# Four tokens moved from the even to the odd core, the recurrent units' second bank released by its copy, output rows padded, the last two chunks in three pieces

**Profiler page.** How to read it: one execution, slowest core, us unless ns; L and a number is a source line. 1 busy time by engine, 2 the same in 40 slices (tenths; PEclk the granted TensorE clock), 3 DMA queues, 4 the chain that set the end, 5 groups by cost and what they waited for, 6 DMA issues and landing times.

```text
span 2250.4 us, 37777 instructions; the slowest of 8 cores (2234.1 to 2250.4 us)
## 1 busy us (share of the span) xinstructions
PE 2085.2 (93%) x14906; PEld 1129.6 (50%) x15200; DVE 972.9 (43%) x1998; ACT 769.2 (34%) x1091; POOL 138.1 (6%) x265
## 2 busy tenths in 40 slices
PE   1359999999999999999999999999999999999995
PEld 0234445455555555555555555555555555555554
DVE  0527997511111112165776664200057766561004
ACT  2328995310000001355455544201144444441001
POOL 0000100000000000000000000000000000000000
PEclk8569999999999999999999999999999999999998
DMA  9987997355565656888998777877677999769973
GB/s 231 189 140 122 145 151 137 74 98 100 113 110 96 110 97 137 177 218 155 183 194 137 124 133 129 171 131 132 123 138 157 168 168 157 136 126 203 181 127 104
DMA packets 60983, 321.89 MB, mean 143 GB/s; under 512 B 7040, under 2 KB 11648, under 8 KB 28800
## 3 DMA queue, kind: packets, MB, share of 16 engines
q0 software_dynamic: 37584, 262.68, 68.4%
q1 hardware_dynamic: 23216, 56.69, 7.6%
HBM read 558.82 MB, written 23.20 MB: 259 GB/s over the span
## 4 chain that ended last, share of the span: by engine, by line
PE 86%; DMA 7%; issue 3%; DVE 2%; ACT 2%; SPq 0%; DVEq 0%; POOL 0%; ACTq 0%; POOLq 0%
PE ps_all L386 85%; DMA sb_w<-w_ada 6%; ACT sb_R L836 1%; DVE sb_R L1377 1%; DMA sb_R<-xm 1%; DVE sb_R L1380 1%; DMA sb_w<-w_in 0%; PE ps_all L444 0%; PE ps_all L419 0%; DVE sb_R L1617 0%; SPq L2261 0%; ACT sb_R L1205 0%; ACT sb_stl L836 0%; DVEq L342 0%; DVE sb_wsm L1377 0%
## 5 line engine op out<-in xcount | busy, mean ns | idle before, releaser
L386 PE MATMUL ps_all<-sb_R,sb_w 128*128 128x512 bf16 (+3 forms) x13796 | 1983.7, 303 | 25.1 <-DVE sb_R L1377 4.0
L386 PEld LDWEIGHTS ps_all<-sb_R,sb_w 128*128 128x128 bf16 x14080 | 1080.6, 98 | 924.2 <-issue 29.3
L836 ACT ACTIVATE sb_R<-ps_all 128x480 f32<-128x480 f32 (+5 forms) x364 | 196.3, 573 | 684.3 <-PE ps_all L386 658.9
L1380 DVE SCALAR_TENSOR_TENSOR sb_R<-sb_R,sb_cvec 128x128 f32<-128x128 f32 (+3 forms) x528 | 330.3, 673 | 30.6 <-ACT sb_R L836 22.9
L1377 DVE TENSOR_TENSOR sb_R<-sb_R 128x608 f32<-128x608 f32 (+7 forms) x163 | 165.7, 1024 | 147.6 <-ACT sb_R L836 136.5
L836 ACT ACTIVATE sb_R<-sb_R 128x608 f32<-128x608 f32 (+5 forms) x184 | 166.8, 927 | 57.2 <-DMA sb_R<-xm 45.1
L836 ACT ACTIVATE sb_R<-ps_all,sb_cvec 128x608 f32<-128x608 f32 (+2 forms) x168 | 155.3, 926 | 20.5 <-PE ps_all L386 16.2
L836 ACT ACTIVATE sb_stl<-ps_all 128x608 f32<-128x608 f32 (+1 forms) x58 | 39.1, 675 | 354.4 <-PE ps_all L386 354.4
L1377 DVE TENSOR_TENSOR sb_wsm<-sb_wsm,sb_stl 128x608 f32<-128x608 f32 x55 | 43.3, 788 | 226.6 <-ACT sb_stl L836 226.6
L1377 DVE TENSOR_TENSOR sb_R<-sb_R,sb_rstd 128x608 f32<-128x608 f32 (+2 forms) x120 | 107.2, 910 | 29.5 <-ACT sb_rstd L836 28.5
L1380 DVE SCALAR_TENSOR_TENSOR sb_rstd<-sb_rstd,ps_all 128x1216 f32<-128x1216 f32 x8 | 11.4, 1422 | 249.2 <-PE ps_all L386 249.2
(11 more groups left out here) (65 smaller groups left out, 549.3 us busy)
## 6 DMA issues: line engine op xcount, KB each, us to landing
sb_w<-w_ffn_up POOLq DMA_DIRECT2D x96, 1024.0 KB, 10.5
sb_w<-w_ada POOLq DMA_DIRECT2D x48, 1024.0 KB, 16.1
sb_w<-w_ffn_down POOLq DMA_DIRECT2D x48, 1024.0 KB, 9.9
sb_w<-w_in POOLq DMA_DIRECT2D x28, 1024.0 KB, 10.7
sb_w<-w_out POOLq DMA_DIRECT2D x16, 1024.0 KB, 10.3
sb_R<-xm SPq DMA_DIRECT2D x4, 2432.0 KB, 39.9
sb_R<-xm SPq DMA_DIRECT2D x32, 304.0 KB, 11.3
x1s<-sb_R SPq DMA_DIRECT2D x32, 304.0 KB, 10.6
```

The source lines that it names most:

```text
L386: ins = self.e.matmul(self.c.ps(b, c1 - c0, c0 - groups[0][0]), lhsT=lhsT, rhs=rhs[:, c0:c1], start=first, stop=last)
L836: self.e.activation(out=out, in_=in_, func=func, **kw).then_inc(signal.sem, signal.count(key))
L1380: self.e.scalar_tensor_tensor(out=out, in0=in0, scalar=scalar, in1=in1, op0=op0, op1=op1).then_inc(signal.sem, signal.count(key))
```

**Timings so far.**

| | before |
|---|---|
| time, median of 3 runs (lowest to highest) | 2251.12 us (2248.98 to 2251.74) |
| profiled execution: time, span of the slowest core | 2252.0 us, 2250.4 us (core 4, role 0) |
| spans of role 0 (cores 0, 2, 4, 6) | 2247.5, 2248.6, 2250.4, 2248.4 us |
| spans of role 1 (cores 1, 3, 5, 7) | 2237.8, 2234.1, 2240.1, 2239.9 us |
| core 4, busy: TensorE, VectorE, ScalarE | 2085.2 us (93%), 972.9 us (43%), 769.2 us (34%) |
| core 4, chain that ended last, by engine | PE 86%, DMA 7%, issue 3%, DVE 2%, ACT 2% |

**Task.**

```
h = rmsnorm(x, g_pre1) * (1 + scale1) + shift1
u_pool, u_lru, g_pool, g_lru = split(h @ w_in)
y_pool = pool_mix(u_pool)                       # trailing means, group linear map
xc = causal_dwconv(u_lru, width 4)
r, i = sigmoid(xc @ w_rg), sigmoid(xc @ w_ig)   # 8 diagonal blocks of 256 channels
a = exp(-8 r softplus(-lambda))
h_t = a_t * h_(t-1) + sqrt(1 - a_t^2) * i_t * xc_t
merged = sigmoid(g_pool) * (y_pool @ w_pool_up) + sigmoid(g_lru) * (y_lru @ w_lru_up)
x = x + gate1 * rmsnorm(merged @ w_out)
up = h2 @ w_ffn_up; gt, val = split(causal_dwconv(up, width 3))
x = x + gate2 * rmsnorm((gelu(gt) * val) @ w_ffn_down)
```

**Modification.**

- T0 goes from 1088 to 1084: role 0 has 1212 columns instead of 1216; role 1 has 1095 instead of 1091 in its own part and 1081 instead of 1085 in the part ahead of it. Half B keeps 608 columns on role 0 and 512 on role 1.
- In a recurrent unit, the first term of the convolution (c0) of the second chunk is no longer read from PSUM. ScalarE copies the chunk to SBUF (lu), that copy releases the banks, and the new `unit_tap` reads the copy later, after the third tanh of the unit before.
- The adaLN steps between z and gates are placed between and behind the later gate products of the unit instead of ahead of the first.
- The DRAM rows of y and of the intermediate x1 are padded to 1216 elements, and half B starts in them at a multiple of 16.
- The last two chunks of half B are computed in three parts (208, 208, 192 columns on role 0; 176, 176, 160 on role 1) instead of two (304, 304; 256, 256).

```diff
@@ -17,12 +17,13 @@
 NCORES = 8
 
 SEQ = 2048
-T0 = 1088
+T0 = 1084
 NSAMP = 128
 SEQS = 16
 TS = 8
 OWNS = (T0, SEQ - T0)
 NMAX = T0 + NSAMP
+NROW = (NMAX + 15) // 16 * 16
 NP = T0 - 3
 NPS = (NP + 1) // 2 * 2
 R_BYTES = 156096
@@ -60,10 +61,13 @@
         n = self.n = npr + NSAMP
         sn = self.sn = (n + 1) // 2 * 2
         snb = self.snb = up64(2 * n) // 2
-        self.nb = 512 if role else n // 2
+        self.nb = 512 if role else (n // 2 + 15) // 16 * 16
         self.na = n - self.nb
-        sb = self.sb = (self.na + 1) // 2 * 2
-        sbb = self.sbb = up64(2 * self.na) // 2
+        nh = max(self.na, self.nb)
+        sb = self.sb = (nh + 1) // 2 * 2
+        sbb = self.sbb = up64(2 * nh) // 2
+        row_b = self.row_b = (self.na + 15) // 16 * 16
+        assert row_b + self.nb <= NROW
         spf = self.spf = (NP + 1) // 2 * 2
         spb = self.spb = up64(2 * NP) // 2
         self.o_hm = 0
@@ -118,8 +122,8 @@
         self.ada_n = [2] * 8 + [1] * 8 if role else [2] * 8
         self.ada_late = [(m, i) for m in (2, 3, 4, 5) for i in range(8)]
         self.halves = {
-            "A": dict(c0=0, n=self.na, npr=self.na, halo=self.halo, y0=0),
-            "B": dict(c0=self.na, n=self.nb, npr=npr - self.na, halo=0, y0=self.na - self.halo),
+            "A": dict(c0=0, n=self.na, npr=self.na, halo=self.halo, row=0),
+            "B": dict(c0=self.na, n=self.nb, npr=npr - self.na, halo=0, row=row_b),
         }
 
     def unit(self, u):
...
@@ -188,7 +192,7 @@
         self.o_lconv_s = do("o_lconv_s", [128, 16, SEQS, 3])
         self.o_lh_s = do("o_lh_s", [128, 16, SEQS])
         self.o_fconv_s = do("o_fconv_s", [128, 96, SEQS, 2])
-        self.x1_d = nc.dram_tensor("x1s", [16, 128, NMAX], F32, kind="Internal").ap()
+        self.x1_d = nc.dram_tensor("x1s", [16, 128, NROW], F32, kind="Internal").ap()
         sb = lambda n, s, dt: st.enter_context(nc.sbuf_tensor("sb_" + n, s, dt))
         self.ones = sb("ones", [128, 128], BF16)
         self.R = sb("R", [128, R_BYTES // 4], F32)
...
@@ -264,7 +268,8 @@
     def parts(self):
 
         n = self.g.nb
-        return ((0, n // 2), (n // 2, n))
+        a = (n // 3 + 15) // 16 * 16
+        return ((0, a), (a, 2 * a), (2 * a, n))
 
     def summed(self, st, hf):
 
@@ -522,10 +527,14 @@
                     self.wait_h(ph.lower(), k)
                     ins = self.mm(b, w[:, k, j * 128:(j + 1) * 128], h[:, k], spans(n), k == 0, k == DK - 1)
                 ins.then_inc(c.z.sem, c.z.count((u, j)))
-            self.lend(b, 3, (c.c0, (u, j)))
+            if j:
+                self.lend(b, 3, (c.lu, (u, 1, "s" if ph == "M" else "p")))
+            else:
+                self.lend(b, 3, (c.c0, (u, 0)))
         c.freed["z", u] = (c.z, (u, 1))
 
-    def gates(self, u):
+    def gates(self, u, blocks=0):
+
         c, g = self.c, self.g
         ph, blk, n, npr = g.unit(u)
         s = u % 2
@@ -541,6 +550,8 @@
                                   kk == 1)
                 ins.then_inc(c.gate.sem, c.gate.count((u, gi, j)))
                 self.lend(b, 3, (c.tg, (u, gi, j)))
+                if gi and j >= 2 - blocks:
+                    self.ada_step()
 
     def lru(self):
         g = self.g
@@ -553,8 +564,7 @@
             if u == g.nu - 2:
                 self.pool_z(3)
             if u + 1 < g.nu:
-                self.ada_step(g.ada_n[u])
-                self.gates(u + 1)
+                self.gates(u + 1, g.ada_n[u])
             if u == g.nu - 2:
                 self.merge_gate(0, "gl")
 
@@ -656,7 +666,7 @@
         self.claim(b, 2)
         groups = [self.groups(hf)]
         if (st, hf) == ("d", "B"):
-            groups = [[part] for part in c.parts()]
+            groups = [[part] for part in c.parts()[0:2]]
         self.wait_ge(c.hi, (st, hf))
         for i, part in enumerate(groups):
             self.mm(b + i, self.hw.ones[:], hi, part, True, False)
@@ -687,9 +697,14 @@
     def sum_part(self, b, part):
 
         c = self.c
+        if part == 2:
+            self.wait_ge(c.rstd, ("d", "B", 0, 0))
+            _, _, hi, lo, _ = c.squares("d", "B")
+            self.mm(b, self.hw.ones[:], hi, [c.parts()[2]], True, False)
+            self.mm(b, self.hw.ones[:], lo, [c.parts()[2]], False, False)
         for ch in (DK - 2, DK - 1):
             self.wait_ge(c.sq, ("d", "B", ch, part))
-            ins = self.mm(b + part, self.hw.ones[:], c.last_squares(ch), [c.parts()[part]], False, ch == DK - 1)
+            ins = self.mm(b + part % 2, self.hw.ones[:], c.last_squares(ch), [c.parts()[part]], False, ch == DK - 1)
         ins.then_inc(c.sums.sem, c.sums.count(("d", "B", part)))
 
     def outproj(self, hf, bg, steps):
@@ -782,22 +797,24 @@
 
         c, g = self.c, self.g
         f_lo, f_hi = c.bfv(g.o_flo, 32, g.sbb), c.bfv(g.o_fhi, 16, g.sbb)
-        bs = [self.ring(), self.ring()]
-        for part in range(2):
+        bs = [self.ring(), self.ring(), self.ring()]
+        for part in range(3):
             for j in range(2):
                 if part == 0:
                     self.claim(bs[j], 2)
+                elif part == 2 and j == 0:
+                    self.claim(bs[2], 2)
+                b = bs[j] + part if part < 2 else bs[2] + j
                 for kp in range(3):
                     w = self.weights(("fd", "B", 7, kp))
                     for k in range(DK):
                         kk = kp * 16 + k
                         f = f_lo[:, kk] if kk < 32 else f_hi[:, kk - 32]
-                        ins = self.mm(bs[j] + part, w[:, k, j * 128:(j + 1) * 128], f, [c.parts()[part]], kk == 0,
-                                      kk == 47)
+                        ins = self.mm(b, w[:, k, j * 128:(j + 1) * 128], f, [c.parts()[part]], kk == 0, kk == 47)
                     if part and j == 0 and kp == 0:
-                        self.sum_part(6, 0)
+                        self.sum_part(6, part - 1)
                 ins.then_inc(c.fd.sem, c.fd.count(("B", DK - 2 + j, part)))
-        self.sum_part(6, 1)
+        self.sum_part(6, 2)
 
     def finish(self):
         self.sum_last(6, "d", "A")
@@ -972,12 +989,32 @@
                 us = U[:, j, 3 + npr:3 + npr + 176].rearrange("p (s t) -> p s t", s=SEQS)
                 self.act(c.lu, (u, j, "s"), us[:, :, 3:11],
                          c.ps(b, NSAMP, npr).rearrange("p (s t) -> p s t", s=SEQS), AF.Copy)
-            if u > 1:
-                self.wait_ge(c.tuu, u - 2)
-            self.act(c.c0, (u, j), xc[:, j, 0:n], c.ps(b, n), AF.Identity, scale=c.cv(CV_WLC + 48 + ch + j),
-                     bias=c.cv(CV_BLC + ch + j))
-
-    def unit_gates(self, u):
+            if j == 0:
+                if u > 1:
+                    self.wait_ge(c.tuu, u - 2)
+                self.act(c.c0, (u, 0), xc[:, 0, 0:n], c.ps(b, n), AF.Identity, scale=c.cv(CV_WLC + 48 + ch),
+                         bias=c.cv(CV_BLC + ch))
+
+    def unit_tap(self, u):
+
+        c, g = self.c, self.g
+        ph, blk, n, npr = g.unit(u)
+        s, ch = u % 2, 2 * blk + 1
+        U = c.f32v(g.o_u, 2, g.su)
+        xc = c.f32v(g.o_xc + s * 2 * 4 * g.sn, 2, g.sn)
+        tap = dict(func=AF.Identity, scale=c.cv(CV_WLC + 48 + ch), bias=c.cv(CV_BLC + ch))
+        if u > 1:
+            self.wait_ge(c.tuu, u - 2)
+        self.wait_ge(c.lu, (u, 1, "p"))
+        ins = self.e.activation(out=xc[:, 1, 0:npr], in_=U[:, 1, 3:3 + npr], **tap)
+        if ph == "M":
+            self.wait_ge(c.lu, (u, 1, "s"))
+            us = U[:, 1, 3 + npr:3 + npr + 176].rearrange("p (s t) -> p s t", s=SEQS)
+            ins = self.e.activation(out=xc[:, 1, npr:n].rearrange("p (s t) -> p s t", s=SEQS), in_=us[:, :, 3:11], **tap)
+        ins.then_inc(c.c0.sem, c.c0.count((u, 1)))
+
+    def unit_gates(self, u, tap=None):
+
         c, g, hw = self.c, self.g, self.hw
         ph, blk, n, npr = g.unit(u)
         s, ch = u % 2, 2 * blk
@@ -1000,6 +1037,8 @@
                 self.act(c.tg, (u, gi, j), dst[:, j, 0:n], c.ps(b, n), AF.Tanh, scale=0.5,
                          bias=hw.dv[:, gi, ch + j:ch + j + 1])
                 b = 3 - b
+                if tap is not None and gi == 0 and j == 0:
+                    self.unit_tap(tap)
         for j in range(2):
             self.wait_ge(c.tg, (u, 0, j))
             self.act(c.ea, (u, j), av[:, j, 0:n], av[:, j, 0:n], AF.Exp, scale=hw.dv[:, 3, ch + j:ch + j + 1],
...
@@ -1043,7 +1084,7 @@
             if u == g.nu - 2:
                 self.pool_evict(3)
             if u + 1 < g.nu:
-                self.unit_gates(u + 1)
+                self.unit_gates(u + 1, u + 2 if u + 2 < g.nu else None)
             self.unit_y(u)
             if u == g.nu - 2:
                 self.wait_ge(self.c.yl, 6)
...
@@ -1319,7 +1360,7 @@
         npr = g.halves["B"]["npr"]
         d = c.f32v(g.o_d, 16, g.sb)
         for ch in (DK - 2, DK - 1):
-            b = 2 * (ch % 3) + part
+            b = 2 * (ch % 3) + part if part < 2 else 2 + ch - (DK - 2)
```

(26 more changed lines are left out.)

**Effect.** Change in run time: -0.46%.

| | before | after |
|---|---|---|
| time | 2251.43 us (median of 4, now with one run more) | 2241.1 us (mean of 2240.31 and 2241.93) |
| ratio to before, 95% interval | | 0.9954, [0.9938, 0.9970] |
| profiled execution: time, span of the slowest core | 2252.0, 2250.4 us | 2241.93, 2240.4 us |
| mean span of role 0, of role 1 (profiled execution) | 2248.7, 2238.0 us | 2239.7, 2234.1 us |

The median of all four executions after is 2263.78 us, because in two of them one die ran at a lower clock; those two are left out of the row above. The kernel became 10.3 us faster (2251.43 - 2241.1). Role 0 lost 9.0 us, not the 16.7 us forecast, and is still the slower role.

What follows compares the result with a forecast made beforehand. TensorE was taken to bound both roles nearly to the end. Role 0: 2250.4 - 6.5 - 7 - 3.2 = 2233.7; role 1: 2240.1 + 6.0 - 9 - 2.8 = 2234.3; time, some 1.5 us above, 2236.0 us, range 2231.0 to 2243.0.

Steps and rivals of the forecast that it cites:

- sum for role 0: Whole span of role 0: 2250.4 - 6.5 (tokens) - 7 (units) - 3.2 (tail) = 2233.7 us.
- the failed term of 7 us: Role 0's recurrent units: no PSUM read on the way and adaLN pieces filling waits save 1 us per unit.
- the four tokens on role 0: Columns per core: four tokens moved take 6.5 us off role 0 and put it onto role 1, less 0.5 us.
- The shorter end: Tail after the last sums: VectorE's 16 operations on fewer elements save 3.6 and 3.2 us; smaller pieces cost TensorE about 0.4.
- 9 us from the units: Role 1's sixteen recurrent units: shorter TensorE waits save 0.6 us per unit, 9 us in all.
- both roles would meet at 2234 us: Spans at the end: role 0 at 2233.7 us and role 1 at 2234.3 us.
- The way to the other side: Role 1's sixteen units: later tap delays VectorE's convolution, each starts 1 us later, time 2260 us; slower had chance 0.03.

**Why the prediction was partly wrong.**

The time fell from 2251.43 to 2241.1 us, and the kernel became faster as forecast, inside the stated range. But the sum for role 0 was 16.7 us, the measured loss 9.0 us. Two of its terms held, one did not. That the time fell into the range is partly the width of the range: without the failed term of 7 us the same sum gives 2242.2 us, nearer to the measured time than the forecast 2236.0 us and still inside the range of 2231.0 to 2243.0.

**Main cause of the gain: the four tokens on role 0.** The slowest core is one of role 0. With nothing but the four tokens moved (and the rows padded), role 0 went from 2246.1 to 2239.9 us and the time to 2242.51 us, ratio 0.9967. The prediction had 6.5 us for it; it measured 6.2 us, the larger part of what role 0 lost. Role 1 got 6.2 us longer, 6.0 forecast; that the two roles moved by the same amount in opposite directions points to the columns and not to the padding.

**The shorter end held.** The last part went from 608 to 384 elements for VectorE's 16 operations. Forecast were 3.2 us for role 0, net of TensorE's 0.4, and 2.8 us for role 1. With three parts in place of two, added to the moved tokens, role 0 lost another 3.7 us and role 1 2.8 us, each measured against the kernel before on the same chip. The operations went from 0.78 to 0.55 us each. In TensorE the smaller pieces cost next to nothing: a matmul of 208 columns came every 90 ns (8.62 us for 96), one of 304 every 131 ns (10.50 us for 80), one of 160 every 71 ns (5.70 us for 80), so the pace followed the columns down to 160.

**The step that failed: the recurrent units.** The prediction said that releasing the second bank by the copy and filling the waits with adaLN pieces would bring 1 us per unit on role 0, 7 us in all. Over the seven intervals from the first projection of the units to the eighth it brought about 0.5 us in all at 1212 columns (means of 163.1 us with the old order and 162.6 us with the new) and 1.1 us at 1216 (163.8 and 162.6 us, from two sessions). Put alone into the kernel before, the new order made role 0's whole span 1.3 us longer, and the time did not move (ratio 1.0004, interval 0.9993 to 1.0014). The argument followed one chain only, from the projection's end through ScalarE's copy, c0 and tanh to the bank. It took for granted that ScalarE would be free when that chain called for it. It was not: before, ScalarE was busy for 21.8 of the 23.23 us of a unit on core 4 and VectorE for 22.4. The tap then raised ScalarE's part. From PSUM c0 was one instruction of 1.37 us; from the copy it is two, 1.28 us for the 1084 prompt tokens and 0.48 us for the 128 sample tokens, 0.4 us more. The 1.3 us of c0 did not leave ScalarE, it moved ahead of work that ended the unit, so the first chunk's copy and c0 of the next unit stood late and TensorE waited 0.74 us for them in place of the 0.63 us at the bank. Most units took 23.34 us against 23.15 us with the old order, both at 1212 columns; one unit, behind adaLN pieces of VectorE, took 23.5 us against 24.4, which is why the stage as a whole did not become longer.

Leaving about 2 us of work out of ScalarE showed which of the two was the limit of such a unit: with the new order it fell from 23.34 to 22.44 us, with the old order it stayed at 23.22 us. Leaving 2.7 us out of VectorE in the new order left such a unit at 23.32 us. So in this kernel one limit was exchanged for another at nearly the same pace. The freed bank would not bring much more with room on ScalarE alone: with 2 us less of ScalarE the seven intervals took 162.7 to 162.9 us on three of four cores, no less than without, because VectorE is the next limit. One unit, in which VectorE had 1.7 us of adaLN pieces more, took 26.2 us there (24.6 us on the one core whose clock did not fall).

The Trainium skill, "Perfetto Trace Analysis", section "Optimizing Scalar/DVE Operations", gives ScalarE about 93 ns of overhead per instruction on SBUF and about 51 ns on PSUM. The trace agrees: in the last part, over the same 192 elements, ScalarE's operation that reads PSUM took 0.33 us and the one that reads SBUF 0.36 us, though they differ in their function too. The tap's 0.48 us for 128 sample tokens is more than this difference explains; what made it so long is not shown.

**Role 1.** The prediction gave it 9 us from the units; it got 4.0 us, from its units ahead of its own tokens. There ScalarE has one copy less and no sample pieces (18.1 us busy in a unit of 20.35 us), so it does have room: these units went from 20.8 us (moved tokens, old order) to 20.3 us (after), and the one interval at the changeover to its own tokens from between 24.4 and 26.3 us to between 21.6 and 22.2 us. Its units over its own tokens stayed at 21.2 us. The two errors did not show in the time, because role 1 was not the slower role in either kernel. The forecast that both roles would meet at 2234 us was wrong: after, they are at 2239.7 and 2234.1 us. The way to the other side that the prediction named, the later tap holding up VectorE in each of role 1's sixteen units by 1 us, did not come, as these unit times show (its own terms give 2260.8 us, not 2260).

**What stays open.** The sum of the parts on role 0, -9.9 + 1.3 = -8.6 us, agrees with the -9.0 us of its profiled spans, and with the time of the whole, -10.3 us with an interval of about 4 us to either side, within the spread. Where role 0 loses the 1.3 us is not shown, as its units were not longer together. The kernel with the old order of the units and all the rest measured 0.9957 against 0.9954, so whether the new order costs the whole kernel 1 us can't be told from the times. Padding alone was not run, and neither was a shorter VectorE with the old order of the units, so how much of the old pace was VectorE's is open.

**What to carry to other kernels.**

Before a wait for a buffer is shortened, add up every engine's work in one period of the loop: a wait of 1 us per unit is worth taking only if the engine that must answer sooner has that time free, and here ScalarE had 21.8 of 23.2 us filled. Moving an operation off the chain but leaving it on the same engine, in a form that costs more, gave about 1 of the 7 us expected when that engine was nearly full. Read the pace over the whole stage and not from one unit: a unit that fell by 0.9 us stood beside one that grew by 2.7, and the stage gained next to nothing. Here the cores shared the work unevenly, and the columns taken off the slower ones were the sure gain: they were worth what the slope of two matmul groups said.

**What the runs showed beyond what was expected.**

- An engine can be almost full without setting the pace. VectorE, with 22.4 to 22.5 us of a 23.3 us unit, was the busiest engine in it, and 2.7 us less for it left such a unit as long; the seven intervals together fell only from 162.2 to 163.0 us to 161.5 to 162.4 us.
- The same role of the same kernel differed from one session to the next by more than many of the terms here: role 1 of the kernel before had a mean span of 2238.0 us in its profile and 2229.7 us over ten runs in another session (2229.3 us over seven in a third), with role 0 at 2248.7 and 2246.2 us. Some 2 us of it lie ahead of the units: their first projection began at 183.4 to 184.6 us on role 0 in the first session and at 181.9 to 182.4 us in the third, where the kernel is the same up to there. Comparisons inside one session were needed to see the 6.2 us of the tokens on role 1 at all.
